# Gate and up of an expert in one transfer of 32 KB rows, and a ring of double pieces

### What is the reference?

```python
x = x + dilated_attention_mixer(rms_norm(x, norm_mix), w_in, q_gain, k_gain, w_out)
h = rms_norm(x, norm_ffn)
grp = top_1(h @ w_group + b_group)                 # one group of 8 experts
top_v, top_i = top_2(h @ w_expert + b_expert, within grp)
gates = p_grp * softmax(top_v)
for token, expert, gate in routed:                 # 1024 pairs, 64 experts
    y = (silu(h @ w_gate[e]) * (h @ w_up[e])) @ w_down[e]
    out[token] += gate * y
return x + out
```

### Which lines change?

The host lays gate and up of an expert side by side, so that a partition's row is 32 KB, and one transfer of 4 MB brings both. The ring becomes 4 double pieces, each of which holds either one pair of gate and up, or two down matrices of experts u and u+1 (u even). Each down is still a transfer of its own. A pair goes into a double piece when both matrices in it have been used: after up of a pair, or after the second of two downs. A down goes into half a double piece. TensorE waits for the whole pair before gate. The first eight matrices are loaded at the same points as before; only the places of down and gate of expert 1 in the ring are other ones.

```diff
-LOADS = 3 * RING
-def matrix_of(n):
-    return divmod(n, 3)
-LOAD_OF = {matrix_of(n): n for n in range(LOADS)}
+DOUBLES = RING // 2
+def pair_at(u):
+    return 3 * (u // 2) + 2 * (u % 2)
+def downs_at(u):
+    return 3 * (u // 2) + 1
+HOLDS = {pair_at(u): "pair" for u in range(RING)}
+HOLDS.update({downs_at(u): "downs" for u in range(RING)})
+FIRST_FILL = {0: (0, 0), 1: (0, 1), 2: (0, 2), 3: (1, 2), 4: (1, 0), 5: (1, 1), 6: (2, 0), 7: (2, 1)}
+FIRST_PARTS = 8
...
-            def wait_used(n, experts_before):
-                e, what = matrix_of((n - RING) % LOADS)
-                if n < RING:
-                    e -= RING
-                sp.wait_ge((gate_psum, up_psum, down_psum)[what], experts_before + (e + 1))
...
+            def load_pair(u, first_expert):
+                d = pair_at(u) % DOUBLES
+                sp.dma_start(pairs_of_ring[:, d, :], w_pair[first_expert + u]).then_inc(pair_in[d], 16)
+            def load_down(u, first_expert):
+                piece = 2 * (downs_at(u) % DOUBLES) + u % 2
+                sp.dma_start(ring[:, piece, :], w_down[first_expert + u]).then_inc(down_in[piece], 16)
+            def wait_pair_space(u, experts_before):
+                k = (pair_at(u) - DOUBLES) % (3 * DOUBLES)
+                before = experts_before - (RING if pair_at(u) < DOUBLES else 0)
+                if HOLDS[k] == "pair":
+                    sp.wait_ge(up_psum, before + next(w for w in range(RING) if pair_at(w) == k) + 1)
+                else:
+                    sp.wait_ge(down_psum, before + max(w for w in range(RING) if downs_at(w) == k) + 1)
+            def wait_down_space(u, experts_before):
+                k = (downs_at(u) - DOUBLES) % (3 * DOUBLES)
+                before = experts_before - (RING if downs_at(u) < DOUBLES else 0)
+                sp.wait_ge((gate_psum, up_psum)[u % 2],
+                           before + next(w for w in range(RING) if pair_at(w) == k) + 1)
+            def load_turn(first_expert, experts_before, filled=()):
+                for u in range(RING):
+                    if ("pair", u) not in filled:
+                        wait_pair_space(u, experts_before)
+                        load_pair(u, first_expert)
+                    if ("downs", u) not in filled:
+                        wait_down_space(u, experts_before)
+                        load_down(u, first_expert)
...
-            for n in range(RING, LOADS):
-                wait_used(n, 0)
-                load(n, 0)
+            load_turn(0, 0, filled=(("pair", 0), ("downs", 0), ("downs", 1), ("pair", 1), ("pair", 2)))
...
-                    for what, n in enumerate((n_gate, n_up)):
-                        pe.wait_ge(ring_in[n % RING], it * (16 * LOADS // RING) + 16 * (n // RING + 1))
+                    pe.wait_ge(pair_in[d], it * (16 * uses_per_turn(pair_at(u))) + 16 * (uses_before(pair_at(u)) + 1))
+                    for what in range(2):
```

More of the change, by code:

```diff
@@ L60, with uses_before, uses_per_turn @@
 EARLY = COLS["router"][0]
-def matrix_of(n):
-    return divmod(n, 3)
-LOAD_OF = {matrix_of(n): n for n in range(LOADS)}
+DOUBLES = RING // 2
[5 more added lines that the diff above has]
+HOLDS.update({downs_at(u): "downs" for u in range(RING)})
+def uses_before(k):
+    return sum(HOLDS[j] == HOLDS[k] for j in range(k % DOUBLES, k, DOUBLES))
+def uses_per_turn(k):
+    return sum(HOLDS[j] == HOLDS[k] for j in range(k % DOUBLES, 3 * DOUBLES, DOUBLES))
+FIRST_FILL = {0: (0, 0), 1: (0, 1), 2: (0, 2), 3: (1, 2), 4: (1, 0), 5: (1, 1), 6: (2, 0), 7: (2, 1)}
+FIRST_PARTS = 8
 def constants():
@@ L84, in constants, with trunk @@
     )
-def trunk(nc, x, params, w_in, w_out, w_gate, w_up, w_down, out):
+def trunk(nc, x, params, w_in, w_out, w_pair, w_down, out):
     ctx = ExitStack()
@@ L109, in trunk @@
         ring = ring_sb[:, :].rearrange("p (s n) -> p s n", s=RING)
+        pairs_of_ring = ring_sb[:, :].rearrange("p (s n) -> p s n", s=DOUBLES)
         region_q = ring[:, RING - 2, :]
@@ L253, in trunk @@
         first_half_in = sem("first_half_in")
-        ring_in = [sem(f"ring_in{s}") for s in range(RING)]
+        pair_in = [sem(f"pair_in{d}") for d in range(DOUBLES)]
+        down_in = [sem(f"down_in{s}") for s in range(RING)]
         tables_ready = sem("tables_ready")
@@ L359, in keys @@
             return (n // PAIRS + 1) * P
-        gate_v = w_gate.rearrange("e (p k) n -> e p (k n)", k=CHUNKS)
-        up_v = w_up.rearrange("e (p k) n -> e p (k n)", k=CHUNKS)
-        down_v = w_down
         HALVES = 2 * BLOCKS
@@ L401, in _ @@
             sp.dma_start(par_sb[:, EARLY:PARAMS], params[:, EARLY:PARAMS]).then_inc(router_in, 16)
[L403 to L415, removed]
@@ L417, in wait_used, with fill @@
-            def wait_used(n, experts_before):
-                e, what = matrix_of((n - RING) % LOADS)
-                if n < RING:
-                    e -= RING
-                sp.wait_ge((gate_psum, up_psum, down_psum)[what], experts_before + (e + 1))
+            def fill(piece, part, signal, parts=2):
+                e, what = FIRST_FILL[piece]
+                width = PIECE // parts
+                source = w_down[e] if what == 2 else w_pair[e][:, what * PIECE:(what + 1) * PIECE]
+                sp.dma_start(ring[:, piece, part * width:(part + 1) * width],
+                             source[:, part * width:(part + 1) * width]).then_inc(signal, 16)
@@ L425, in _ @@
             sp.wait_ge(proj_done, BLOCKS * TILES)
-            load(1, 0)
+            fill(1, 0, first_half_in, parts=1)
             sp.wait_ge(split_done, W_IN_PARTS + W_OUT_PARTS)
-            load(0, 0)
+            fill(0, 0, pair_in[0], parts=1)
             sp.wait_ge(attn_psum, UNITS - PAIRS // 2)
-            load_half(RING - 1, 0)
+            fill(7, 0, first_half_in)
             sp.wait_ge(mix_first, 1)
-            load_half(3, 0)
-            load_half(5, 0)
+            fill(3, 0, first_half_in)
@@ L435, in _ @@
+            fill(5, 0, first_half_in)
             sp.wait_ge(attn_psum, UNITS)
-            load_half(RING - 1, 1)
+            fill(7, 1, first_half_in)
             sp.wait_ge(mix_first, 2)
[L438 to L443, removed]
+            fill(2, 0, first_half_in)
+            fill(4, 0, first_half_in)
@@ L444, in _ @@
+            sp.wait_ge(mix_psum, 2 * TILES - 1)
+            fill(2, 1, down_in[2])
+            fill(4, 1, first_half_in)
+            sp.wait_ge(mix_psum, 2 * TILES)
+            fill(3, 1, down_in[3])
+            fill(5, 1, pair_in[2])
             sp.wait_ge(logit_psum, TILES)
             sp.wait_ge(ssq2_done, TILES)
-            load(RING - 2, 0)
-            for n in range(RING, LOADS):
-                wait_used(n, 0)
-                load(n, 0)
+            fill(6, 0, pair_in[3], parts=1)
@@ L450, in _ @@
+            load_turn(0, 0, filled=(("pair", 0), ("downs", 0), ("downs", 1), ("pair", 1), ("pair", 2)))
             with sp.Fori(1, EXPERTS // RING) as turn:
-                for n in range(LOADS):
-                    wait_used(n, turn * RING)
-                    load(n, turn * RING)
+                load_turn(turn * RING, turn * RING)
             sp.wait_ge(routing_done, 1)
@@ L459, in _ @@
                     with sp.Fori(0, EXPERTS // RING) as turn:
-                        for n in range(LOADS):
-                            wait_used(n, r * EXPERTS + turn * RING)
-                            load(n, turn * RING)
+                        load_turn(turn * RING, r * EXPERTS + turn * RING)
             for t in range(TILES):
@@ L686, in _ @@
             passes = pe.value_load(counts_i[0:1, 0:1], min_val=ITERS, max_val=ITERS * MAX_ROUNDS)
-            pe.wait_ge(first_half_in, 5 * 16)
+            pe.wait_ge(first_half_in, FIRST_PARTS * 16)
             with pe.Fori(0, passes) as it:
@@ L692, in _ @@
                     sets = it * 2 + b
-                    n_gate, n_up, n_down = (LOAD_OF[u, what] for what in range(3))
+                    d = pair_at(u) % DOUBLES
+                    down_piece = 2 * (downs_at(u) % DOUBLES) + u % 2
                     if e == 0:
@@ L712, in _ @@
                                           xT[:, b, k, SLOTS * e:SLOTS * (e + 1)],
-                                          ring[:, n % RING, k * FF + j * P:k * FF + (j + 1) * P],
+                                          ring[:, 2 * d + what, k * FF + j * P:k * FF + (j + 1) * P],
                                           start=(k == 0), stop=(k == CHUNKS - 1))
@@ L726, in _ @@
                     pe.wait_ge(hiddenT_done, done + 1)
-                    pe.wait_ge(ring_in[n_down % RING], it * (16 * LOADS // RING) + 16 * (n_down // RING + 1))
+                    pe.wait_ge(down_in[down_piece],
+                               it * (16 * uses_per_turn(downs_at(u))) + 16 * (uses_before(downs_at(u)) + 1))
                     pe.wait_ge(y_done_act, done + 1)
@@ L732, in _ @@
                             last = mm(bank[6][SLOTS * q:SLOTS * (q + 1), 0:256], hiddenT[:, SLOTS * j:SLOTS * (j + 1)],
```

(5 more changed lines are left out.)

### What does the profiler show before the change?

How to read it: one execution, slowest core, us unless ns; L and a number is a source line. 1 busy time by engine, 2 the same in 40 slices (tenths; PEclk the granted TensorE clock), 3 DMA queues, 4 the chain that set the end, 5 groups by cost and what they waited for, 6 DMA issues and landing times.

```text
span 1249.8 us, 30011 instructions
## 1 busy us (share of the span) xinstructions
PE 996.4 (80%) x13310; PEld 719.2 (58%) x13310; DVE 355.9 (28%) x846; ACT 264.0 (21%) x638; POOL 102.9 (8%) x97
## 2 busy tenths in 40 slices
PE   7999999998996777677768676777778686668777
PEld 6888867676664555455545454554555454445454
DVE  4544454436321212121212121212122121212123
ACT  6446454435111101110111011110111110111010
POOL 2000155541000000000000000000000000000000
PEclk9999999999998989998988998989888899989889
DMA  6332141028999999999999999999999999999983
GB/s 218 102 101 68 68 162 59 1 100 329 428 426 425 424 425 427 425 425 427 427 424 425 426 426 425 426 425 427 426 426 426 426 424 426 426 425 425 427 374 155
DMA packets 38502, 426.77 MB, mean 341 GB/s; under 512 B 3552, under 2 KB 3680, under 8 KB 13152
## 3 DMA queue, kind: packets, MB, share of 16 engines
q1 hardware_dynamic: 38368, 424.67, 81.4%
HBM read 422.56 MB, written 2.10 MB: 340 GB/s over the span
## 4 chain that ended last, share of the span: by engine, by line
PE 48%; DMA 44%; issue 4%; ACT 3%; DVE 2%; SPq 0%; DVEq 0%; ACTq 0%
DMA ring<-w_down 43%; PE bank L711 8%; PE bank L732 6%; PE bank L682 6%; PE bank L677 6%; PE bank L488 4%; PE bank L490 4%; PE bank L489 4%; PE bank L535 2%; PE bank L558 2%; PE bank L544 2%; PE bank L600 1%; PE bank L514 1%; PE bank L718 1%; DVE regions L1195 0%
## 5 line engine op out<-in xcount | busy, mean ns | idle before, releaser
L711 PE MATMUL bank<-ring,regions 128*32 128x128 f32 x8192 | 250.4, 276 | 63.8 <-DMA ring<-w_up 59.7
L711 PEld LDWEIGHTS bank<-ring,regions 128*32 128x32 f32 x8192 | 220.3, 111 | 129.0 <-DMA ring<-w_up 70.6
L732 PE MATMUL bank<-ring,regions 128*32 128x256 f32 x2048 | 163.1, 464 | 92.3 <-DMA ring<-w_down 76.4
L682 PE MATMUL bank<-regions 128*128 128x512 f32 x272 | 139.8, 641 | 33.7 <-issue 33.7
L732 PEld LDWEIGHTS bank<-ring,regions 128*32 128x32 f32 x2048 | 79.9, 128 | 149.0 <-issue 104.0
L677 PEld LDWEIGHTS bank<-regions 128*128 128x128 f32 x1024 | 129.9, 206 | 35.0 <-issue 35.0
L677 PE MATMUL bank<-regions 128*128 128x128 f32 x1024 | 142.1, 296 | 0.0
L1199 DVE COPY regions<-bank 32x256 f32<-32x256 f32 x128 | 54.3, 424 | 291.8 <-PE bank L732 291.0
L918 ACT ACTIVATE regions<-bank 128x128 f32<-128x128 f32 x64 | 17.7, 277 | 544.8 <-PE bank L711 544.8
L1181 DVE TENSOR_TENSOR regions<-regions,bank 128x512 f32<-128x512 f32 x136 | 93.3, 687 | 78.9 <-PE bank L682 76.9
L1195 DVE TENSOR_TENSOR regions<-regions,bank 128x128 f32<-128x128 f32 x64 | 18.4, 288 | 285.4 <-ACT regions L918 285.4
(11 more groups left out here) (141 smaller groups left out, 836.8 us busy)
## 6 DMA issues: line engine op xcount, KB each, us to landing
ring<-w_gate SPq DMA_DIRECT2D x63, 2048.0 KB, 37.3
ring<-w_up SPq DMA_DIRECT2D x62, 2048.0 KB, 36.8
ring<-w_down SPq DMA_DIRECT2D x62, 2048.0 KB, 35.7
ring<-w_in SPq DMA_DIRECT2D x12, 1024.0 KB, 5.2
ring<-w_out SPq DMA_DIRECT2D x2, 2048.0 KB, 9.0
ring<-w_up SPq DMA_DIRECT2D x4, 1024.0 KB, 6.4
ring<-w_down SPq DMA_DIRECT2D x4, 1024.0 KB, 7.3
regions<-x SPq DMA_DIRECT2D x4, 512.0 KB, 8.3
```

The lines of the kernel that those rows point to most:

```text
L682: return mm(bank[to][:, :], spread[:, b, t, :], y_rows[:, b, half * 512:(half + 1) * 512], start=True, stop=True).then_inc(combine_psum, 1)
L711: last = mm(bank[2 + u % 2][SLOTS * j:SLOTS * (j + 1), what * P:(what + 1) * P], xT[:, b, k, SLOTS * e:SLOTS * (e + 1)], ring[:, n % RING, ...
L732: last = mm(bank[6][SLOTS * q:SLOTS * (q + 1), 0:256], hiddenT[:, SLOTS * j:SLOTS * (j + 1)], ring[:, n_down % RING, j * D + q * 256:j * D ...
```

### How long did it take before?

| | |
|---|---|
| time, median of 3 | 1251.72 us |
| the profiled execution: time, span | 1251.79 us, 1249.8 us |
| PE busy | 996.4 us (80% of the span) |
| DVE, ACT busy | 355.9 us, 264.0 us |
| moved by DMA | 426.77 MB in 38502 packets |
| chain that ended last: PE, DMA | 48%, 44% |
| idle time of L732 (down matmuls), most of it ended by a load of down | 92.3 us, 76.4 us |
| idle time of L711 (gate and up matmuls), most of it ended by a load of up | 63.8 us, 59.7 us |
| median from issue to landing of a 2 MB load of gate, up, down | 37.3, 36.8, 35.7 us |

### What was predicted before the run?

The prediction took the expert stretch as bound by the weight stream: 1251.7 + 10.8 (dry queue) + 1 (tail) − 6 (faster rate) = 1257.5 us, rounded to 1257, range 1248 to 1265 us.

### Faster or slower?

Slower: a run takes 0.57% more time than it did.

The changed kernel takes 1259.56 us (median of 6 runs, 1255.71 to 1260.91), the kernel before beside it 1252.37 us (6 runs). The ratio is 1.0057, 95% interval 1.0042 to 1.0073: the change costs about 7 us. The profiled execution of after took 1257.09 us and has a span of 1255.3 us, 5.5 us more than that of before. Five later runs of the same kernel gave 1255.5 us and a ratio of 1.0037 (1.0023 to 1.0051), so the size of the loss is 4 to 7 us.

A forecast was written before the change was run, and what follows sets the result against it.

The forecast's parts named there:

- The expert stretch is bound by the weight stream: Between 400 and 700 us DMA engines are busy throughout at 426 GB/s; only the stream's idle time and rate move the end.
- idle time of the stream comes out whole at the end: In the expert stretch, the stream never has slack after the start to give back the 10.8 us it runs dry.
- Size of the hole, 10.8 us: At the first refills, pair 3 waits for expert 1's down matmuls until 324.64 us; the queue is dry from 313.85 us.
- Later waits for two matrices cost nothing: After the start, such waits find 6 MB (14.8 us) queued behind the awaited down and cost nothing.
- The rate gives back 6 us: In the weight stream, eight packets fewer per engine and expert, about 16 ns each, over 61 pairs: at most 7.8, taken 6.
- The tail costs 1 us: At the last expert, gate waits for up; gate's start to down matmuls takes 5.11 us against 4.92 for the last down.
- The sum: Whole kernel: 1251.7 us before, plus 10.8 for the hole, plus 1 for the tail, minus 6 for the rate: 1257.5 us.
- The other way out that was named: Paired part runs 2.5% faster, giving back 15 us of some 600 us pair traffic: 1248 us or lower; faster given 0.18.

### Why was the prediction right?

The forecast was 1257 us (1248 to 1265), slower with a chance of 0.60. Measured were 1259.56 us, a ratio of 1.0057 (1.0042 to 1.0073), and 1255.5 us in five later runs. The main cause is a hole in the weight stream at its start. Gate and up of expert 3 are now one transfer that needs a whole double piece (room for two 2 MB matrices), so it waits for both down matrices in it to be used. All loads stand in one queue, so nothing else is issued: for 11.1 us counted from the issues, 9.6 us counted from the packets, the engines have no weights to move (DMA share 0.02 from 320 to 324 us). The same hole made in the kernel before, by one added wait, cost 9.8 us (1251.75 to 1261.54 us). Ordering the first refills of the changed kernel so that the hole goes brought 1248.75 us, less than before the change. Part of the hole's cost is given back by the longer rows, 3 to 4 us.

Step by step:

- The expert stretch is bound by the weight stream, and idle time of the stream comes out whole at the end: right in the main. With the hole alone in the kernel before, the stream from the first refill to the last landing was 10.5 us longer for 10.9 us of empty queue. In the changed kernel, taking out 9.8 us of empty queue made the stream only 7.2 to 8.1 us shorter; why is open.
- Size of the hole, 10.8 us, from the issue of the down of expert 2 at 308.93 us plus 4.92 us of work to the end of expert 1's down matmuls: right; the profile after shows 11.1 us by the same working.
- Later waits for two matrices cost nothing, because 6 MB lie queued: right in what it costs, wrong as a picture. The 16 engines do not drain the queue together. The fast ones did run dry, with a share of 0.94 and 390 GB/s from 1120 to 1140 us; it cost nothing because the slowest engine, on which every transfer waits, was no slower for it (14.930 us an expert after, 15.015 before, and 14.997 with 16 KB rows in the same ring).
- The rate gives back 6 us: this is the term that was mis-sized. Its price came from comparing 415 with 426 GB/s in a short, mixed stretch, which made 16 ns fixed cost a packet. The packets themselves take 309, 611 and 1213 ns for 8, 16 and 32 KB, so a longer one saves 7 to 9 ns; 8 x 9 ns x 61 experts is 4.4 us. With 16 KB rows put back the stream was 3.0 to 3.9 us longer with the hole and 3.2 us longer without it. No gain beyond the rows is shown: with 16 KB rows in the double pieces the stream was 1.0 us shorter than in the kernel before where both had the hole (934.1 against 935.1 us), and 1.6 us longer where the hole was reordered away (926.2 against 924.6 us, with about 1.3 us of the hole left).
- The tail costs 1 us, more at a lower clock: its mechanism is there, its size was about 0.2 us at the full clock, and the clock decides the rest for both kernels. The last down waited 0.3 us for its matmuls in one execution of the changed kernel and 3.0 us in another, because gate and up then ran at half the clock (6.36 us in place of 3.70). From the last landing to the end the changed kernel took 14.9 and 17.6 us. The kernel before took 16.3 us, because there the last down matmuls ran at the lower clock, and 14.6 us with these matmuls at the full clock in the run with the added wait. So in the profiled pair the tail was 1.4 us shorter after the change, not longer.
- The sum was 5.8 us; the ratios of the two sets of runs, 0.57% and 0.37% of 1252 us, stand for 7.1 and 4.6 us. That it came so close is in part luck: more was expected back from the rows than they gave (6 against 3 to 4 us), and more was charged for the hole than it was worth in the changed kernel (10.8 us, where taking out 9.8 us of it gave 7.2 to 8.1).

The other way out that was named, 15 us given back by a paired part that runs 2.5% faster, did not happen: 32 KB in one packet take 0.7% less than in two. The Trainium skill ("DMA: Bandwidth & Descriptors", section "Where 436 GB/s comes from") puts the ceiling of the 16 ports at 435.2 GB/s. This case's packets agree: 16 engines with 1213 ns for 32 KB make 432 GB/s, with 611 ns for 16 KB 429 GB/s, so there was little left to gain by longer rows.

### What carries over to other kernels?

When a stream sets the end, look for the first refills of the ring apart from the steady state: there the compute has everything it needs and frees pieces one by one, and a transfer that needs two of them holds all that stand behind it in the same queue. Merging two loads into one gave 3 to 4 us over 60 experts here, and one wait for the merged space cost 9.8 us at once when it was put alone into the kernel before; ordering the first refills by when their space comes free kept the gain (1248.75 us). Price a longer row from the durations of single packets of different sizes in the trace, not from the rates of two stretches.

### What did the runs show of the hardware?

The 16 DMA engines do not keep pace with each other in one queue; here they fall into two groups of eight. In the kernel before, the fast eight need 14.67 to 14.68 us an expert, about 24 packets of 611 ns, and the slow eight 14.99 to 15.02 us. At the last transfer the two groups are 18.7 us apart (1212.21 to 1230.94 us), the first and the last engine 22.5 us, and the last sets the time. A mean of 426 GB/s hides this; a DMA share that sinks from 1.00 to 0.78 and 0.29 over the last 40 us of a stream shows it. Why eight are slower is open. Other packets, from the queue for instructions, share the engines: 35 between 400 and 700 us, 1.07 us each in the mean. If all of them fell on the slow eight they would take 4.7 us from each in that time, an estimate, where the slow eight lose 6.8 us to the fast; this was not tested, and the trace does not name the engine of a packet.

A shorter queue did no harm here as long as the slow engines stayed fed: with loads that landed 24 to 27 us after their issue in place of 36 to 37 us, the fast engines were held 7 to 11 us ahead of the slowest in place of 22.5 us, and the slowest one's step was none the longer.

TensorE's clock at a single point can be worth half as much as the change under study: with the same weights landed at the same time, the last gate and up took 6.36 us in one execution of the changed kernel (granted clock 0.50 from 1235 to 1240 us) and 3.70 us in another (1.00), and the whole span differed by the same 2.7 us. What decides which clock is granted there stays open: an idle of 3.84 us was followed once by 6.36 us and once by 3.70 us.
